# One block for heads, out-projection and latent keys in a two-layer streaming encoder on 8 cores

**Profiler page.** The page is one execution under the profiler, slowest core; times in us unless marked ns, Lnnn a source line. Parts: engine busy times, 40 slices in busy tenths (PEclk is TensorE's granted clock), DMA queues, the critical chain, the costliest instruction groups (busy, mean ns, idle before and its releaser), DMA issues. The chain is left out here.

```text
span 849.4 us, 12644 instructions; the slowest of 8 cores (679.2 to 849.4 us)
## 1 busy us (share of the span) xinstructions
PE 767.5 (90%) x4004; PEld 628.8 (74%) x4004; DVE 513.3 (60%) x1249; ACT 455.0 (54%) x1299; POOL 255.9 (30%) x530
## 2 busy tenths in 40 slices
PE   4699999999999999999999999984999996786875
PEld 3578888888888888888888888864788876664662
DVE  3588767767757767767776776762443433357413
ACT  4677656656666656665765565652332322347332
POOL 0254434434444434444434434431000001210000
PEclk9899999999999999999999999997899998799788
DMA  7751111111111111111111111102534216346300
GB/s 218 232 170 45 41 35 45 38 48 37 49 32 47 37 35 45 50 36 47 32 41 44 47 38 31 48 29 86 153 106 115 60 47 193 112 126 197 113 19 21
DMA packets 55495, 62.57 MB, mean 74 GB/s; under 512 B 7104, under 2 KB 39872, under 8 KB 55424
## 3 DMA queue, kind: packets, MB, share of 16 engines
q1 hardware_dynamic: 55424, 61.71, 24.7%
HBM read 55.63 MB, written 6.06 MB: 73 GB/s over the span
## 5 line engine op out<-in xcount | busy, mean ns | idle before, releaser
L111 PE MATMUL core_a_pj<-core_wide_h,core_a_xTh 128*128 128x512 f32 x512 | 215.3, 421 | 12.0 <-DVE core_wide_l L548 10.6
L112 PE MATMUL core_a_pj<-core_wide_l,core_a_xTh 128*128 128x512 f32 x512 | 203.8, 398 | 0.0
L113 PE MATMUL core_a_pj<-core_wide_h,core_a_xTl 128*128 128x512 f32 x512 | 203.7, 398 | 0.0
L483 ACT ACTIVATE core_a_p<-core_a_sc,core_a_nmax 128x256 f32<-128x256 f32 (+7 forms) x128 | 94.8, 742 | 73.2 <-DVE core_a_nmax L597 69.8
L111 PEld LDWEIGHTS core_a_pj<-core_wide_h,core_a_xTh 128*128 128x128 f32 x512 | 97.6, 191 | 30.5 <-issue 10.6
L113 PEld LDWEIGHTS core_a_pj<-core_wide_h,core_a_xTl 128*128 128x128 f32 x512 | 97.1, 190 | 23.8
L112 PEld LDWEIGHTS core_a_pj<-core_wide_l,core_a_xTh 128*128 128x128 f32 x512 | 97.9, 191 | 17.7
L698 POOL TENSOR_TENSOR core_a_roped<-core_a_xcos,core_a_xsin 128x128 f32<-128x128 f32 x128 | 82.9, 667 | 74.0 <-DVE core_a_xsin L644 74.0
L469 ACT ACTIVATE core_a_aT<-core_a_tr 128x512 f32<-128x512 f32 (+2 forms) x96 | 47.2, 492 | 106.9 <-PE core_a_tr L375 106.9
L597 DVE TENSOR_REDUCE core_a_nmax<-core_a_sc 128x1 f32<-128x256 f32 (+7 forms) x128 | 97.0, 758 | 4.4
L390 PE MATMUL core_a_o<-core_a_v,core_a_aT 128*128 128x128 f32 x576 | 77.4, 280 | 0.5 <-ACT core_a_aT L469 0.4
(11 more groups left out here) (190 smaller groups left out, 1381.4 us busy)
## 6 DMA issues: line engine op xcount, KB each, us to landing
core_a_raw<-in_w_in_a SPq DMA_DIRECT2D x64, 256.0 KB, 2.8
core_p_raw<-in_w_b SPq DMA_DIRECT2D x24, 192.0 KB, 3.0
core_a_xraw<-in_xT SPq DMA_DIRECT2D x8, 512.0 KB, 4.5
core_oin<-in_x SPq DMA_DIRECT2D x8, 512.0 KB, 5.4
scratch_o<-core_a_og SPq DMA_DIRECT2D x64, 64.0 KB, 1.5
core_oin<-scratch_o SPq DMA_DIRECT2D x8, 512.0 KB, 5.4
core_oa_x<-in_x SPq DMA_DIRECT2D x8, 512.0 KB, 4.1
core_w_out_b<-in_w_out_b SPq DMA_DIRECT2D x2, 2048.0 KB, 19.3
```

Source lines behind the costliest of these rows:

```text
L111: pe.matmul(out, stat[0], mov[0], start=first, stop=False)
L112: pe.matmul(out, stat[0], mov[1], start=False, stop=False)
L113: return pe.matmul(out, stat[1], mov[0], start=False, stop=last)
L483: act.activation(dst.rearrange("p (b n) -> p b n", b=len(ch)), sc[:, ch[0][0]:ch[0][0] + len(ch), 0:ch[0][2]], ACT.Exp, bias=nmax[:, mp:mp ...
```

**Timings so far.**

| what | value |
|---|---|
| time, median of 3 runs (lowest, highest) | 847.39 us (846.55, 847.54) |
| the profiled execution's own time, and its span on core 7 | 851.57 us, 849.4 us |
| spans of cores 0 to 7 | 679.2, 715.6, 832.2, 810.8, 849.0, 847.9, 845.2, 849.4 us |
| busy on core 7: PE, DVE, ACT, POOL | 767.5 (90%), 513.3 (60%), 455.0 (54%), 255.9 us (30%) |

**Reference program.**

```python
o = differential_attention(rmsnorm(x) @ w_in_a)          # 8 heads; per-head norm; SiLU gate
x = x + o @ w_out_a                                      # out-projection, residual
kv_a = rmsnorm(x, norm_kv) @ w_dkv                       # latent key projection, 256 + 64 columns
ckv = rmsnorm(kv_a[..., :KV_LORA], norm_ckv)
kpe = rope(kv_a[..., KV_LORA:], pos)
cq, g = split(rmsnorm(x, norm_b) @ w_in_b, [Q_LORA])     # own rows: 384 + 1024 columns
q = rmsnorm(cq, norm_cq) @ w_uq
x = x + (latent_attention(q, ckv, kpe) * silu(g)) @ w_out_b
y = rmsnorm(x, norm_f)
```

**Modification.** On all roles but that of core 0, `layer_a_heads` goes on, in the same block, with the out-projection and the latent key projection of every tile; `out_projection` and `project_b` are not called there. The heads' outputs of the first two tiles are read back some steps before the heads end, and the second half of `w_out_a` is loaded and split in the last three steps. Each tile's latent projection runs on TensorE behind the next tile's out-projection. The latent weights are split at the first two tiles, those of the queries (on roles with 7 or more tiles) at the following four. A new block, `project_own`, then holds the query and gate projections of the own rows. The tensors share storage that the heads no longer need (class `Late`); `fill` is False, and its branches are not run.

```diff
+            def out_projection():              # TensorE
+                if not fill:
+                    turn("o", 0, 0)
+                    turn("o", 0, 1)
+                    out(0, 0, range(KC))
+                for t in range(N):
+                    if t >= 1 and not (fill and t == 1):
+                        out(t, 0, range(KC))
+                    if t >= 1:
+                        turn("x", t - 1, 0)
+                        turn("x", t - 1, 1)
+                    out(t, 1, range(0, 4))
+                    if t + 1 < N and not (fill and t == 0):
+                        turn("o", t + 1, 0)
+                        turn("o", t + 1, 1)
+                    out(t, 1, range(4, KC))
+                    if t >= 1:
+                        latent(t - 1)
+                turn("x", N - 1, 0)
+                turn("x", N - 1, 1)
+                latent(N - 1)
+            def latent(p):
+                pe.wait_ge(t_lo, at[("x", p, 1)] + 1)
+                if p == 0:
+                    pe.wait_ge(og_ready, STEPS)
+                else:
+                    pe.wait_ge(ckv_ready, p)
+                for k in range(KC):
+                    if p == 0:
+                        pe.wait_ge(w_split, FIRST + 2 * KC + k + 1)
+                    slot = p % late.ring
+                    last = matmul3(pe, ops[:, 0:KVL + ROPE], (late.yT[0][:, slot, k, :], late.yT[1][:, slot, k, :]),
+                                   (late.dkv[0][:, k, :], late.dkv[1][:, k, :]), k == 0, k == KC - 1)
+                last.then_inc(dk_done, 1)
             run_steps(step)
+            if late:
+                out_projection()
...
             def items_in(c):                   # weight row blocks of a step
                 h1 = c // N + 1
-                a, b = (ITEMS * s // N for s in (c % N, c % N + 1))
-                return [n for n in range(ITEMS * h1 + a, ITEMS * h1 + b) if n % ITEMS < KC or h1 < HEADS]
+                if c >= STEPS:
+                    return range(FIRST + KC + 4 * (c - STEPS - 1), FIRST + KC + 4 * (c - STEPS)) if late and c > STEPS else range(0)
+                each = ITEMS if h1 < HEADS else KC
+                return range(ITEMS * h1 + each * (c % N) // N, ITEMS * h1 + each * (c % N + 1) // N)
+            def late_items(t):
+                if t < 2:
+                    return range(FIRST + 2 * KC + 4 * t, FIRST + 2 * KC + 4 * t + 4)
+                if not late.early_cq:
+                    return range(0)
+                tiles = min(N, 6) - 2
+                return range(FIRST + 3 * KC + KC * (t - 2) // tiles, FIRST + 3 * KC + KC * (t - 1) // tiles) if t < 2 + tiles else range(0)
...
+            def out_projection():              # VectorE
+                if not fill:
+                    lo("o", 0, 0)
+                    lo("o", 0, 1)
+                for t in range(N):
+                    if t >= 1:
+                        lo("x", t - 1, 0)
+                        lo("x", t - 1, 1)
+                    if t + 1 < N and not (fill and t == 0):
+                        lo("o", t + 1, 0)
+                        lo("o", t + 1, 1)
+                    dve.wait_ge(x1_loaded[t % 2], 16 * (t // 2 + 1))
+                    for j in range(2):
+                        cols = slice(j * 512, (j + 1) * 512)
+                        dve.wait_ge(y_done, y_count[t, j])
+                        dve.tensor_tensor(x1[:, t % 2, cols], y_bank(t, j), x1[:, t % 2, cols], ALU.add).then_inc(added, 1)
+                    dve.wait_ge(x_r_ready, t + 1)
+                    dve.tensor_scalar(xn, x1[:, t % 2, :], x_rms[:, t:t + 1], None, ALU.mult).then_inc(xn_ready, 1)
+                    if t == 0:
+                        dve.wait_ge(gains_loaded, 16)
+                    for n in late_items(t):
+                        split_item(n)
+                    if t >= 1:
+                        finish_latent(t - 1)
+                lo("x", N - 1, 0)
+                lo("x", N - 1, 1)
+                finish_latent(N - 1)
...
+def project_own(nc, dram, signals, spent, role, late, pending, queries_up, cqT, gate, consts, ident):
+    CHUNKS = [QL, 384, 384, 256]
+    steps = [(ch, j) for ch in range(4) for j in range(OWN)]
...
+            w_uq, gcq = queries_up             # SyncE
+            for n in range(ITEMS):
+                load_item(n)
+                if n == 3:
+                    sp.dma_start(gcq[:], dram["norm_cq"]).then_inc(up_loaded, 16)
+                    for k in range(3):
+                        sp.dma_start(w_uq[:, k, :], dram["w_uq"][k * P:(k + 1) * P, :]).then_inc(up_loaded, 16)
...
+            for n in range(STEPS + 2):         # TensorE
+                if n < STEPS:
+                    ch, j = steps[n]
+                    slot = role.own_at[j] % late.ring
+                    wait(pe, proj_free, n - 1)
+                    for k in range(KC):
+                        if ch >= LOADED and j == 0:
+                            pe.wait_ge(w_split, KC * (ch - LOADED) + k + 1)
+                        last = matmul3(pe, pj[0:R, n % 2, 0:CHUNKS[ch]], (yTh[:, slot, k, 0:R], yTl[:, slot, k, 0:R]),
+                                       (w[ch][0][:, k, :], w[ch][1][:, k, :]), k == 0, k == KC - 1)
+                    last.then_inc(proj_done, 1)
```

More of the change, by code:

```diff
@@ L113, in matmul3, with __init__, place, by_row @@
     return pe.matmul(out, stat[1], mov[0], start=False, stop=last)
-def layer_a_heads(nc, dram, signals, spent, role, wide, xin, og, o_stored, load_heads, ident, consts):
+class Late:
+    RAW = KC * (KVL + ROPE)
+    def __init__(self, role):
+        N = len(role.tiles)
+        self.ring = max(2, len(role.own))
+        self.y_at = 4 * D
+        self.w_at = self.y_at + 2 * self.ring * D
+        self.cq_at = self.w_at + 2 * self.RAW
+        self.early_cq = N >= 7
+        self.words = max(2 * KC * N * P, self.cq_at + (KC * QL if self.early_cq else 0))
+        self.key_words = max(2 * N * P, KC * QL if self.early_cq else 0)
+    def place(self, store, keys, latents, kpe, gains):
+        def by_row(at, width):
+            return store[:, at:at + KC * width].rearrange("p (k n) -> p k n", k=KC)
+        def by_tile(at, tiles):
+            return store[:, at:at + tiles * D].rearrange("p (a k n) -> p a k n", a=tiles, k=KC)
+        self.store, self.keys, self.latents, self.kpe, self.gains = store, keys, latents, kpe, gains
+        self.oT = by_tile(0, 2), by_tile(2 * D, 2)
+        self.yT = by_tile(self.y_at, self.ring), by_tile(self.y_at + self.ring * D, self.ring)
+        self.dkv = by_row(self.w_at, KVL + ROPE), by_row(self.w_at + self.RAW, KVL + ROPE)
+        self.cq = (by_row(self.cq_at, QL), keys[:, 0:KC * QL].rearrange("p (k n) -> p k n", k=KC)) if self.early_cq else None
+        self.gate = by_row(0, 384), by_row(self.w_at, 384)
+def layer_a_heads(nc, dram, signals, kept, spent, role, late_store, x1_rows, wide, xin, og, o_stored, o_loaded, load_heads, ident, consts):
     N = len(role.tiles)
@@ L129, in layer_a_heads @@
     ITEMS = KC + (4 if role.sample else 0)
+    late = late_store
+    fill = False
+    FIRST = ITEMS * HEADS
     KEYS = (SLOTS if role.sample else N) * P
@@ L199, in layer_a_heads @@
         masks_loaded, masks_ready, ga_loaded = sem("a_masks_loaded"), sem("a_masks_ready"), sem("a_ga_loaded")
-        block = ctx.enter_context(nc.Block())
+        if late:
+            x1, xn = p0_store[:, 0:2 * D].rearrange("p (a n) -> p a n", a=2), aT_store[:, 0:D]
+            ckv = late.latents[:, 0:N * KVL].rearrange("p (t n) -> p t n", n=KVL)
+            kpe, gckv = late.kpe, roped[:, 0, :]
+            x_ssq, x_ms, x_rms = sb("o_ssq", [P, N, 2]), sb("o_ms", [P, N]), sb("o_rms", [P, N])
+            d_ssq, d_ms, d_rms = (sb(f"d_{n}", [P, N]) for n in ("ssq", "ms", "rms"))
+            x1_loaded, x1_stored = ([where(f"o_{n}{j}") for j in range(2)] for n, where in (("x1_loaded", sem), ("x1_stored", kept)))
+            latent_stored = kept("d_stored")
+            gains_loaded, gckv_loaded, cs_again = sem("o_gains_loaded"), sem("d_gckv_loaded"), sem("d_cs_loaded")
+            turned, t_hi, t_lo = sem("o_turned"), sem("o_t_hi"), sem("o_t_lo")
+            y_done, added, x_squared, x_ms_ready, x_r_ready, xn_ready = (sem(f"o_{n}") for n in
+                ("y_done", "added", "squared", "ms_ready", "r_ready", "xn_ready"))
+            dk_done, dk_squared, dk_ms_ready, dk_r_ready = (sem(f"d_{n}") for n in ("done", "squared", "ms_ready", "r_ready"))
+            dk_rope, kpe_ready, ckv_ready = sem("d_rope"), sem("d_kpe_ready"), sem("d_ckv_ready")
@@ new lines, in layer_a_heads @@
+        block = ctx.enter_context(nc.Block())
+        seq = [("o", 0)]
+        for t in range(N):
+            if t >= 1:
+                seq.append(("x", t - 1))
+            if t + 1 < N:
+                seq.append(("o", t + 1))
+        seq.append(("x", N - 1))
+        at = {(kind, t, j): 2 * n + j for n, (kind, t) in enumerate(seq) for j in range(2)}
```

(188 more changed lines are left out.)

266 lines of the change are left out of this document (233 added, 33 removed).

**Predicted.** Cores 4 to 7 were taken to set the end, the new block bound by its weight loads: 7 + 104 + 25 + 3 + 6 + 5 + 30 = 180 against 183 us, 3 us saved, 844 us, between 837 and 850.

**After the run.** Slower: a run takes 1.6% more time than it did.

| | before | after |
|---|---|---|
| time, median (lowest, highest) | 847.46 us (846.55, 848.83), 4 runs | 861.20 us (860.60, 861.53), 4 runs |
| ratio after to before, 95% interval | | 1.0158 [1.0141, 1.0176] |
| the profiled execution's own time, its longest span | 851.57 us, 849.4 us (core 7) | 861.53 us, 856.0 us (core 4) |
| spans of cores 4 to 7 in it | 849.0, 847.9, 845.2, 849.4 us | 856.0, 852.0, 854.7, 850.6 us |

The account below looks back on a forecast made before the run.

Parts of the forecast that it names:

- a gain, from closing gaps on TensorE: End of the first layer: a shorter first seam, and latent products run dense at 0.15 us each inside the out-projection.
- a cost, from weights loaded late: New block: 4.2 MB of gate weights start only there, with 2.4 MB of query weights between; some 30 us.
- first seam: Between last values and out-projection: 10.8 us before, shrinking to 7 us as VectorE still has work before the first product.
- out-projection: TensorE's out-projection in the merged block: keeps its 104 us.
- seven latent projections: Moved into the out-projection and run dense: 24 products, 3.6 us each, 25 us together.
- a wait for their weights: First latent projection in the merged block: waits about 3 us, its weights being split behind the second tile's norm.
- the last tile: End of the merged block: the last tile's turn and latent projection cost 6 us.
- The second seam: Between out-projection and projections in the kernel before: 6.9 us lost waiting for the normed last tile.
- the load-bound block: New block of query and gate projections: some 30 us with four buffers, against about 14 us of TensorE work.
- the last tile's norm chain and the block's end: Behind the last tile's latent projection: about 5 us more.
- The way to the slower side: New block: four-buffer ring turns over slower behind the query weights, block 36 us, time 850 us; slower given 0.19.
- The prediction's best rate: Weight loads in the new block: 279 GB/s, from the busiest stretch, giving 23.5 us for the loads.

Follow-up runs that it names:

- the typical trace of the kernel before: The kernel before, unchanged, run once more for a second trace: 847.24 us, longest span 844.7 us.

**Why the prediction was wrong.**

The prediction was 844 us, 3 us faster, between 837 and 850; measured were 861.2 us, 13.7 slower. It had foreseen both a gain, from closing gaps on TensorE, and a cost, from weights loaded late. The gain came out at half its size and the cost larger than its estimate, so that their difference has the other sign.

**The main cause.** The weights of the gate, and those of the query up-projection, are now loaded only after the latent key projections are done, where TensorE has too little work to cover them. With the loads alone put late in the kernel before, its blocks left apart, the time was 861.2 us, the same as with the whole change, and the stretch from the last latent product to the last gate product took 37.2 us in place of 17.7. With no gate weights loaded in the last block, the changed kernel took 841.9 us, and that stretch 21.9 us.

**The step that failed: the gain.** The prediction took the time from the last value product to the last latent product from 163.7 us, read on core 7, to 7 + 104 + 25 + 3 + 6 = 145 (first seam, out-projection, seven latent projections, a wait for their weights, the last tile): 18.7 us gained by a shorter seam and denser products. On the mean of cores 4 to 7 it fell from 160.8 (the typical trace of the kernel before) to 151.1, by 9.7. Of these, 6.7 are not the merged block's: the kernel before gained them too, when its late loads were taken out from under the latent projections (45.4 to 38.7 us). The prediction had read the gaps there as a loss that the merged, dense order removes; they came mostly of the weights loaded and split there. The merging itself is worth some 3 us: from the last value product to the last gate product 191.3 us with late loads alone, 188.3 with the merged block. These are one trace each, and the two traces of the kernel before differ by as much; but the longest spans of four runs each, 858.6 and 855.8 us on the mean, say the same.

**Its terms.** The first seam, estimated at 7 us, fell from 11.3 to 9.9. The prediction counted four weight rows that VectorE has still to split. It did not count that ScalarE waits for the loads of these rows before it takes the first half of the first turned tile, and that both halves are turned into one PSUM bank, so that the second turn began 6.7 us after TensorE had been ready on core 4 (6.6 to 7.5 us on the others). This is read from the order of the instructions and the trace; no run changed it. Out-projection and latent projections were given 104 + 25 + 3 + 6 = 138 us and took 141.2. The second seam, where the normed last tile is waited for, did not shrink: TensorE stood idle there for 3.4 and 1.7 us before, and stands now for 2.7 us at the turn of the last tile, which has nothing to run under it, and for 3.8 us at the start of the new block.

**The cost of late weights.** The prediction gave 30 us for the load-bound block and 5 us for the last tile's norm chain and the block's end, 35 us in place of core 7's 19.5: a loss of 15.5 us. Counted from the last latent product, 37.2 in place of 17.7 were measured, a loss of 19.5; 33.4 of the 37.2 lie behind the new block's first product. So this cost was seen, and the block's estimate some 3 us short. The way to the slower side that the prediction named, a block of 36 us, was the right place. What was measured of its parts: leaving out the 2.4 MB of up-projection weights took 6.0 us off, eight buffers in place of four 3.9 us. The prediction's reading that the gate weights had been loaded beneath the latent projections holds for half of them at most: of 24 row blocks 8 were split there, and the loads of 4 more were under way when the latent projections ended. Its sum did not rest on that.

**The baseline.** The sum of 180 us was set against 183 us from the slowest core of one profiled execution, whose own time, 851.57 us, stood 4 us above the 847.39 us of the timed runs; both figures were at hand. A second trace, of 847.24 us, has 178.5 us for the same work on the mean of cores 4 to 7. Against that even the predicted 180 us are no gain.

**Outside the spans.** The run's time exceeds its longest span by 1.6 to 2.7 us in the kernel before and by 4.9 to 5.5 us in the changed one, so 3 of the 13.7 us lie outside what the trace holds. The changed kernel without gate weights has 2.2 us, and the kernel before with late weights 2.3 to 2.7; the changed kernel without up-projection weights, or with eight buffers, has some 5 like itself. What makes these 3 us was not found. The late weights in the kernel before cost 13 us within the spans, so they reach 861.2 us without them; in the changed kernel the merged block's gain of 3.0 us is spent on them. That the two times agree so closely is chance.

The miss of 17.2 us adds up, within 0.3: 8.3 in the sum of the terms (188.3 less 180), 4.7 in the baseline (183.2 of core 7 less 178.5), 3 outside the spans, 1.5 in the stretches before and behind these four.

**The clock** explains little. On core 4 the new block's first products start 0.32 us apart for 5.4 us, at the level of 1.2 GHz (granted clock 0.57 in that window), and later ones 0.17 us apart, at 2.4 GHz; that is 2 to 3 us. Behind the longest wait for weights, 6.0 us, another 12 products start 0.32 us apart, some 2 us more. Without the gate weights the block begins as cold (granted clock 0.56 in its first window) and still ends 15.3 us sooner.

A merged block with the gate and up-projection loads kept beneath its latent projections was not run, so whether the 3.0 us can be had without the late loads stays open.

**What to carry to other kernels.**

A load that hides beneath a stretch of work is a part of that stretch: when the work moves, ask where the load goes and what is left to cover it, and price the new place by bytes, queue order and buffer round trips. A gap beside such a load may be the load's own doing; then it goes with the load and not with the merging. Before netting a gain against a cost of the same size, check whether the profiled execution's own time is that of the timed runs, and take the stretch from a typical one. Moving work earlier in program order gains only what its other inputs allow, here a PSUM bank and weight splits queued ahead on the same engine.

**What the runs showed of the hardware.**

In 5 us windows the DMA engines of core 4 moved 387 GB/s (changed kernel) and 417 GB/s (without gate weights). The prediction's best rate, 279 GB/s, was a mean over 10 us; the second half of that window, of core 7 in the same trace of the kernel before, has 351:

```profile
715.00:720.00 5.00, 2.78 (x19) 2.52 (x18) 2.68 (x8) 1.96 (x6) 1.80 (x7) 1.00 0.98 351
```

So the rate of a short burst is not read from a window longer than the burst.

The part of a run's time outside the longest traced span was not constant between kernels of nearly the same program: about 2 us in three kernels, about 5 us in the three others, steady within 1.2 us from run to run.
